# Hybrid backbone: the order of work on VectorE and ScalarE before retention in layer 2, and PSUM banks 6 and 7 for the Fourier result

### Which function is being tuned?

```python
aq, ak, av, rq, rk, rv, rgf, rgb, fu = split_proj(a_lat @ w_in)
q = axial_rope(rms_norm(split_heads(aq, ATT_Q_HEADS), q_g), row_tab, col_tab)
k = axial_rope(rms_norm(split_heads(ak, ATT_KV_HEADS), k_g), row_tab, col_tab)
...
lq = rope_rotate(lq, *t_tab)          # retention queries
lk = rope_rotate(lk, *t_tab)          # retention keys
...
def head_group_norm(o, g):
    mu = jnp.mean(o, axis=-1, keepdims=True)
    var = jnp.mean(jnp.square(o - mu), axis=-1, keepdims=True)
    y = (o - mu) * lax.rsqrt(var + EPS)
    return y.reshape(o.shape[0], o.shape[1], -1) * g.astype(jnp.float32)
...
def fourier_mix(u, w):
    ...
    y = jnp.fft.fft2(uf, axes=(1, 3), norm='ortho').real
    return jnp.einsum('blgc,gcd->blgd', y, w.astype(jnp.float32)).reshape(b, l, FOURIER_WIDTH).astype(u.dtype)
...
m_lat = jnp.concatenate([att_lat, ret_lat, four_lat], axis=-1) @ w_out
```

### What was edited?

In layer 2 ScalarE takes the root of the mean squares two units earlier (in unit 8, ahead of that unit's weight rounding). VectorE does the retention query rotations in unit 9, right after the root, then `qk` of tiles 0 and 1; the retention key rotations and the centring at unit 12; and `qk` of tiles 2 to 5 last. In layer 1 the centring is part of unit 17, which leaves its place in the order as it was. In both layers the Fourier result for latent tokens goes to PSUM banks 6 and 7 instead of psA, and its high and low parts are formed as two pieces of 512 columns. VectorE's low pieces and the low parts of the first attention queries are placed in the first two retention tiles; TensorE waits for the low parts only ahead of the first retention transpose, which writes bank 6. In layer 1 the context's Fourier result is formed before that of the latent tokens.

```diff
@@ -725,6 +725,11 @@
             link(nc.scalar.activation(lgt[:, 1, 0:8], lgt[:, 0, 0:8], ACT.Exp, scale=-1.0))
             nc.scalar.activation(lgt[:, 2, 0:8], lgt[:, 1, 0:8], ACT.Ln, bias=1.0).then_inc(S["prep_e"], 1)
 
+        def qk_root(l):
+
+            act.wait_ge(S["qk_var"], l + 1)
+            nc.scalar.activation(srt[:, :, :], ssq[:, :, :], ACT.Sqrt).then_inc(S["qk_sqrt"], 1)
+
         def prep_tables(l):
             act.wait_ge(S["prep_lg"], 4 * l + 4)
             act.wait_ge(S["tmp_in"], 96 * (l + 1))
@@ -809,6 +814,8 @@
                             nc.scalar.activation(dst, src, ACT.Silu if g == 3 else ACT.Copy).then_inc(S["p_ready"], 1)
                 if l and u == 0:
                     norm_root(4)
+                if l and u == 8:
+                    qk_root(l)
                 hi_static(u0 + u + 2)
                 if l and u < 2:
                     for k in range(4 * u, 4 * u + 4):
@@ -817,9 +824,8 @@
                     prep(l)
                 if u == 2:
                     prep_tables(l)
-                if u == 9:
-                    act.wait_ge(S["qk_var"], l + 1)
-                    nc.scalar.activation(srt[:, :, :], ssq[:, :, :], ACT.Sqrt).then_inc(S["qk_sqrt"], 1)
+                if l == 0 and u == 9:
+                    qk_root(l)
 
             if l == 0:
                 act.wait_ge(S["rk_ready"], NL)
@@ -857,13 +863,14 @@
                     q = slice(64 * g, 64 * g + 64)
                     nc.scalar.activation(qs[q, b % 2, g, :, :], qT[q, :, b * P:(b + 1) * P], ACT.Copy).then_inc(S["qb_hi"], 1)
 
+            n_items = 8 * TT[l]
+            if l == 0:
+                act.wait_ge(S["y_ready"], 1)
+                nc.scalar.activation(Ahi[:, 6:8, LAT:COLS], psB[:, 0:512].rearrange("p (a b) -> p a b", a=2), ACT.Copy).then_inc(S["y_hi"], 1)
             query_hi(0)
-            n_items = 8 * TT[l]
-            act.wait_ge(S["y_ready"], 2 * l + 1)
-            nc.scalar.activation(Ahi[:, 6:8, 0:LAT], psA[:, :].rearrange("p (a b) -> p a b", a=2), ACT.Copy).then_inc(S["y_hi"], 1)
-            if l == 0:
-                act.wait_ge(S["y_ready"], 2)
-                nc.scalar.activation(Ahi[:, 6:8, LAT:COLS], psB[:, 0:512].rearrange("p (a b) -> p a b", a=2), ACT.Copy).then_inc(S["y_hi"], 1)
+            act.wait_ge(S["y_ready"], l + 2)
+            for c in range(2):
+                nc.scalar.activation(Ahi[:, 6 + c, 0:LAT], (ps6, ps7)[c][:, :], ACT.Copy).then_inc(S["y_hi"], 1)
 
             def retention(s):
                 if 1 <= s < TT[l] + 1:
@@ -1268,11 +1275,22 @@
                 rotate(Pr[:, t, 0:256], 4, rope[:, t, 2, :], rope[:, t, 3, :], 1, "rk_ready")
 
 
-            work = {2: [(prep_gains, l)], 5: [(prep_masks, l)] + ([(fourier_copy, 0)] if l == 0 else []), 6: [(q_squares, t) for t in (0, 1, 2)], 7: [(q_squares, t) for t in (3, 4, 5)], 9: [(k_squares,)],
-                    11: [(qk_roots,), (qk, 0)], 12: [(qk, 1)], 13: [(qk, 2)], 14: [(qk, 3)], 15: [(qk, 4)],
-                    16: [(qk, 5), (rq, 0)], 17: [(rq, 1), (rq, 2), (rq, 3)]}
+            def centre(t):
+
+                v = Pr[:, t, 256:512].rearrange("p (h d) -> p h d", h=4)
+                dve.wait_ge(S["p_ready"], evac_index[l, 2, t])
+                link(V.tensor_reduce(vm[:, t, :], v, axis=AX, op=ALU.add, negate=True), "v_sum")
+                V.scalar_tensor_tensor(out=v, in0=bc(vm[:, t, :], 2, [P, 4, HD]), scalar=1.0 / HD, in1=v, op0=ALU.mult, op1=ALU.add)\
+                    .then_inc(S["v_ready"], 1)
+
             if l == 0:
-                work = {u: [w for w in ws if w[0] is not rq] for u, ws in work.items()}
+                work = {2: [(prep_gains, l)], 5: [(prep_masks, l)] + [(fourier_copy, 0)], 6: [(q_squares, t) for t in (0, 1, 2)], 7: [(q_squares, t) for t in (3, 4, 5)],
+                        9: [(k_squares,)], 11: [(qk_roots,), (qk, 0)], 12: [(qk, 1)], 13: [(qk, 2)], 14: [(qk, 3)], 15: [(qk, 4)],
+                        16: [(qk, 5)], 17: [(centre, t) for t in range(NT)]}
+            else:
+                work = {2: [(prep_gains, l)], 5: [(prep_masks, l)], 6: [(q_squares, t) for t in range(NT)], 8: [(k_squares,)],
+                        9: [(qk_roots,)] + [(rq, t) for t in range(NL)] + [(qk, 0), (qk, 1)],
+                        12: [(rk, t) for t in range(NL)] + [(centre, t) for t in range(NT)], 14: [(qk, t) for t in (2, 3, 4, 5)]}
             for u in range(2, UP):
                 if l == 0:
                     if u in (8, 12, 16):
@@ -1284,17 +1302,6 @@
                         mod_unit(S["mod_used"], w - MOD0, w - 8, w % 4, modraw[:, w % 2, :], maccs[w // 4 % 2])
                 for f, *args in work.get(u, []):
                     f(*args)
-            if l:
-                for t in range(NL):
-                    rk(t)
-
-            for t in range(NT):
-                v = Pr[:, t, 256:512].rearrange("p (h d) -> p h d", h=4)
-                dve.wait_ge(S["p_ready"], evac_index[l, 2, t])
-                link(V.tensor_reduce(vm[:, t, :], v, axis=AX, op=ALU.add, negate=True), "v_sum")
-                V.scalar_tensor_tensor(out=v, in0=bc(vm[:, t, :], 2, [P, 4, HD]), scalar=1.0 / HD, in1=v, op0=ALU.mult, op1=ALU.add)\
-                    .then_inc(S["v_ready"], 1)
-
             def states(e0, e1):
 
                 for e in range(e0, e1):
@@ -1319,10 +1326,15 @@
 
             V.tensor_scalar(Zs[:, 1, :, FL:LAT], zb[:, :, LAT - FL:0:-1], -1.0, None, ALU.mult).then_inc(S["zb_evac"], 1)
             states(8, NST_E)
-            dve.wait_ge(S["y_hi"], 2 * l + 1)
-            V.tensor_tensor(Alo[:, 6:8, 0:LAT], psA[:, :].rearrange("p (a b) -> p a b", a=2), Ahi[:, 6:8, 0:LAT], ALU.subtract).then_inc(S["y_lo"], 1)
-            if l == 0:
-                dve.wait_ge(S["y_hi"], 2)
+
+            def y_low(c):
+
+                dve.wait_ge(S["y_hi"], 3 * l + (2 if l == 0 else 1) + c)
+                V.tensor_tensor(Alo[:, 6 + c, 0:LAT], (ps6, ps7)[c][:, :], Ahi[:, 6 + c, 0:LAT], ALU.subtract).then_inc(S["y_lo"], 1)
+
+            def y_context():
+
+                dve.wait_ge(S["y_hi"], 1)
                 V.tensor_tensor(Alo[:, 6:8, LAT:COLS], psB[:, 0:512].rearrange("p (a b) -> p a b", a=2), Ahi[:, 6:8, LAT:COLS], ALU.subtract).then_inc(S["y_lo"], 1)
 
             def query_lo(b, g):
@@ -1335,9 +1347,8 @@
             n_items = 8 * TT[l]
 
             def retention(s):
-                if s == TT[l] - 1:
-                    query_lo(0, 0)
-                    query_lo(0, 1)
+                if l == 0 and s == 0:
+                    y_context()
                 if s < TT[l]:
                     t, r = s, l * NT + s
                     dve.wait_ge(S["sc_ready"], r + 1)
@@ -1346,6 +1357,9 @@
                     for d in range(2):
                         V.tensor_tensor(md_at(t, d).rearrange("p (s n) -> p s n", s=2), pair[t % 2][:, :].rearrange("p (s n) -> p s n", s=2)[:, :, 0:256],
                                         decay[:, d, :, :].rearrange("p (s q) n -> p s (q n)", s=2), ALU.mult).then_inc(S["md_ready"], 1)
+                if s < 2:
+                    y_low(s)
+                    query_lo(0, s)
                 if 1 <= s < TT[l] + 1:
                     t, r = s - 1, l * NT + s - 1
                     g = gst[:, t % 3]
@@ -1774,17 +1788,18 @@
             pe.wait_ge(S["za_evac"], l + 1)
             pe.wait_ge(S["zb_evac"], l + 1)
             pe.wait_ge(S["prep_wd"], 2 * l + 2)
-            for c in range(2):
-                for s in range(2):
-                    last = mm(psA[:, c * 512:(c + 1) * 512], WCS[:, s, c, :], Zs[:, s, c, :], start=(s == 0), stop=(s == 1))
-            last.then_inc(S["y_ready"], 1)
             if l == 0:
                 pe.wait_ge(S["zc_evac"], 2)
                 for c in range(2):
                     for s in range(2):
                         last = mm(psB[:, c * 256:(c + 1) * 256], WCS[:, s, c, :], Zc[:, s, c, :], start=(s == 0), stop=(s == 1))
                 last.then_inc(S["y_ready"], 1)
-            pe.wait_ge(S["y_lo"], 2 * l + (2 if l == 0 else 1))
+            for c in (1, 0):
+                if c == 0:
+                    pe.wait_ge(S["st_ready"], (l + 1) * 4 * NST_E)
+                for s in range(2):
+                    last = mm((ps6, ps7)[c][:, :], WCS[:, s, c, :], Zs[:, s, c, :], start=(s == 0), stop=(s == 1))
+            last.then_inc(S["y_ready"], 1)
 
             n_items = 8 * TT[l]
 
@@ -1794,6 +1809,8 @@
                     tc = slice(t * P, (t + 1) * P)
                     if t >= 2:
                         pe.wait_ge(S["md_ready"], 2 * (r - 1))
+                    if l == 0 and t == 1:
+                        pe.wait_ge(S["y_lo"], 1)
                     for h in range(4):
                         q = slice(64 * (h % 2), 64 * (h % 2) + 64)
                         c0 = 512 * (h % 2) + P * (h // 2)
@@ -1823,6 +1840,8 @@
                 if 3 <= s < TT[l] + 3:
                     t, r = s - 3, l * NT + s - 3
                     pe.wait_ge(S["ro_ready"], r + 1)
```

(2 more changed lines are left out.)

### What did one profiled run look like?

One profiled execution on the slowest core, in us unless ns is written; L12 is line 12 of the kernel. 1 busy time (PEld: TensorE's weight loads), 2 busy tenths in 40 slices (PEclk: granted clock), 3 DMA queues, 4 the chain that ended last, 5 costly groups with the idle time before them and its releaser, 6 DMA issues.

```text
span 1708.5 us, 23030 instructions
## 1 busy us (share of the span) xinstructions
PE 1609.2 (94%) x8800; PEld 1368.0 (80%) x8800; DVE 1046.6 (61%) x1479; ACT 588.8 (34%) x949; POOL 587.2 (34%) x324
## 2 busy tenths in 40 slices
PE   6899989989999999999999988997999799999998
PEld 2788878978888888888888877886898688888887
DVE  5779856867765867666466776297554544444442
ACT  4522435652532121221212344243662432322321
POOL 1326661012333222233222553346003344444442
PEclk9899998989999999999999999999899899999999
DMA  9333111105333434344343422221002233323332
GB/s 324 108 123 111 50 44 50 51 7 154 95 97 124 123 109 138 99 130 142 96 127 99 148 87 76 72 87 38 1 1 74 62 92 94 98 89 95 98 99 86
DMA packets 168653, 162.33 MB, mean 95 GB/s; under 512 B 6624, under 2 KB 132208, under 8 KB 168560
## 3 DMA queue, kind: packets, MB, share of 16 engines
q1 hardware_dynamic: 168560, 161.02, 30.6%
HBM read 158.90 MB, written 2.10 MB: 94 GB/s over the span
## 4 chain that ended last, share of the span: by engine, by line
PE 70%; DVE 13%; issue 8%; ACT 5%; DMA 2%; POOL 1%; SPq 1%; DVEq 0%; POOLq 0%; ACTq 0%
PE psA L1912 26%; PE psB L1912 25%; PE ps L1884 2%; DVE Ab L1424 2%; DVE macc L1032 1%; DVE scr L1228 1%; PE psA L1697 1%; PE psA L1698 1%; PE psA L1699 1%; PE psB L1697 1%; PE psB L1698 1%; PE psB L1699 1%; DVE Alo L1082 1%; PE psS L1699 1%; PE psS L1698 1%
## 5 line engine op out<-in xcount | busy, mean ns | idle before, releaser
L525 POOL TENSOR_TENSOR Wlo<-raw,Whi 128x1024 fp32r<-128x1024 f32 x158 | 384.3, 2432 | 829.8 <-ACT Whi L663 829.8
L663 ACT ACTIVATE Whi<-raw 128x1024 fp32r<-128x1024 f32 x181 | 191.4, 1059 | 633.5 <-PE psB L1912 277.8
L1424 DVE TENSOR_TENSOR Ab<-Tb 128x512 f32<-128x512 f32 (+2 forms) x68 | 167.9, 2469 | 176.1 <-ACT Tb L922 176.0
L1912 PE MATMUL psA<-Ahi,Whi 128*128 128x512 f32 (+1 forms) x432 | 138.6, 363 | 11.5 <-issue 5.1
L1912 PE MATMUL psB<-Ahi,Whi 128*128 128x512 f32 (+1 forms) x424 | 135.2, 362 | 2.6 <-POOL Wlo L529 2.3
L1912 PE MATMUL psA<-Ahi,Wlo 128*128 128x512 f32 (+1 forms) x432 | 137.6, 361 | 0.0
L1912 PE MATMUL psA<-Alo,Whi 128*128 128x512 f32 (+1 forms) x432 | 136.9, 359 | 0.0
L1912 PE MATMUL psB<-Ahi,Wlo 128*128 128x512 f32 (+1 forms) x424 | 134.9, 361 | 0.0
L1912 PE MATMUL psB<-Alo,Whi 128*128 128x512 f32 (+1 forms) x424 | 134.3, 360 | 0.0
L1204 DVE SCALAR_TENSOR_TENSOR X<-psB,modT,X 128x256 f32<-128x256 f32 (+1 forms) x104 | 67.1, 664 | 107.6 <-PE psB L1912 107.5
L1912 PE MATMUL psA<-Hhi,Whi 128*128 128x512 f32 (+1 forms) x368 | 117.4, 361 | 14.3 <-DVE X L1204 12.9
(11 more groups left out here) (331 smaller groups left out, 3543.0 us busy)
## 6 DMA issues: line engine op xcount, KB each, us to landing
raw<-in_w_ff_dram SPq DMA_DIRECT2D x135, 512.0 KB, 4.1
modraw<-in_w_mod_dram SPq DMA_DIRECT2D x72, 512.0 KB, 4.2
raw<-in_w_in_dram SPq DMA_DIRECT2D x36, 512.0 KB, 3.7
modst<-in_w_mod_dram SPq DMA_DIRECT2D x16, 512.0 KB, 5.9
raw<-in_w_out_dram SPq DMA_DIRECT2D x16, 512.0 KB, 4.3
modat<-in_w_mod_dram SPq DMA_DIRECT2D x8, 512.0 KB, 3.8
macc<-in_w_ff_dram SPq DMA_DIRECT2D x5, 512.0 KB, 3.6
modraw<-in_dft_lat_dram SPq DMA_DIRECT2D x8, 257.0 KB, 3.7
```

The source lines that it names most:

```text
L525: nc.gpsimd.tensor_tensor(Wlo[:, s, :], raw[:, s, :], Whi[:, s, :], ALU.subtract).then_inc(S["lo_done"], 1)
L663: nc.scalar.activation(whis[slot], raws[slot], ACT.Copy).then_inc(S["hi_done"], 1)
L1424: V.tensor_tensor(Ab[:, k % 2, c0:c1], Tb[:, k % 2, c0:c1], Tb[:, k % 2, c0:c1], ALU.mult).then_inc(S["h_full"], 1)
L1912: last = mm(dst[:, c0:c1], wt, x[:, i, c0:c1], start=f, stop=e)
```

### What were the times without the change?

| what | value |
|---|---|
| median of 3 runs (lowest, highest) | 1720.36 us (1719.24, 1743.6) |
| the profiled execution, its own time | 1710.32 us |
| span of the profiled execution | 1708.5 us |
| TensorE matmul busy | 1609.2 us, 94% |
| VectorE busy | 1046.6 us, 61% |
| ScalarE busy | 588.8 us, 34% |
| GpSimd busy | 587.2 us, 34% |
| chain that ended last, by engine | PE 70%, DVE 13%, issue 8%, ACT 5%, DMA 2% |
| mean granted TensorE clock | 0.977 of full speed |

### Did it help?

Faster: a run takes 0.94% less time than it did.

The median went from 1718.44 us (12 runs, 1710.54 to 1743.6) to 1701.37 us (12 runs, 1699.49 to 1706.19). The ratio is 0.9906 with a 95% interval of 0.9881 to 0.9930, so the change makes the kernel about 1% faster; the medians are 17.1 us apart. The profiled executions lie closer together, at 1708.5 and 1701.4 us of span.

What follows compares the result with a forecast made beforehand. TensorE was taken to bound the kernel, held up by VectorE at the entry to retention. Removed waits of 13.7 us, less 1 us per layer and 1.7 us for later waits, left 10 us: 1710 us, range 1703 to 1719 us.

Steps and rivals of the forecast that it cites:

- the rotations and the centring of layer 2: Layer 2 retention entry: TensorE's waits of 4.0 us for key rotation and 1.4 us for centred values nearly all go.
- 10 us for the removed waits: Whole kernel: removed TensorE waits sum to 13.7 us; after what is given back, 10 us or 0.6% is left.
- what the first tiles give back: First retention tiles: moved subtractions delay masked scores; 2.1 us slack hides most, 1 us charged per layer.
- later waits on loads or VectorE: Later in the kernel: such waits take up part of the gain, 1.7 us.
- the wait at the last tile: Last retention tile: low queries make products wait 2.5 us for masked scores in both layers together; moving them removes it.
- The feared loss: Layer 2: attention tiles 2 to 5 end some 8 us after the projection, transposes wait, time about 1724 us.

### Why was the prediction right and wrong?

**The main cause of the measured gain** is that TensorE no longer stands still ahead of retention: 13.7 us of such waits became 0.8 us. That pays in two ways of similar size. The first is the length of the waits. Among runs whose mean granted clock is 0.975 or more, the kernel before has a median of 1710.6 us (22 of 53 runs) and the kernel after one of 1701.4 us, 9.2 us less. A little of this is still clock, since these runs of before have a median clock of 0.977 and those of after 0.979. At an equal clock of 0.977 the medians are 8.6 us apart (8 and 3 runs), at 0.978 they are 7.1 us apart (7 and 3 runs), and the two profiled spans differ by 7.1 us as well. So the waits are worth 7 to 9 us. The rest of the 17.9 us between the overall medians of 1719.3 and 1701.4 us, 9 to 11 us, is clock. In 31 of 53 runs the kernel before has a mean clock of 0.959 to 0.974 and a median of 1724.3 us; the kernel after has no such run in 25.

**What brings the low clock.** It goes with the 2.75 us that TensorE waited in layer 1 for the low part of the Fourier result. The kernels that keep it (the kernel before, the one with the new order of layer 2 alone, the one with all of layer 2's part alone) have a low mean clock, under 0.975, in 46 of 77 runs. The kernels without it have none in 44. With a wait put back there into the changed kernel, 2.0 us long, 4 of 12 runs had a clock of 0.967 to 0.973 and took 1711.8 to 1719.4 us, beside 1704.2 us for the other eight. With the low queries of layer 1 moved back alone, none of 7 runs did. The length of a wait does not decide it by itself: with the Fourier result in banks 6 and 7 and the old order of layer 2, TensorE still waited 4.0 us for the retention keys in layer 2, and none of 12 runs had a low clock. One execution with a low clock is seen in a profile, in the kernel with the order of layer 2 alone: right behind the 2.75 us wait the granted clock was 0.51 over 21 us of retention, that is 1.2 GHz, and the sixteen products of a tile took 3.67 us instead of 2.00. The Trainium skill (TensorE: Matmul & The Clock Gate, Part 1: The HAM clock gate, "What's actually happening") says that the clock is gated by how busy TensorE has been recently, and that the watching runs freely, without regard to when a kernel starts. By that rule one program can meet it in different phases, and the runs agree: the same kernel has mean clocks from 0.959 to 0.979.

**Right: the rotations and the centring of layer 2.** The prediction read 4.0 and 1.4 us of waiting off the trace and expected nearly all to go, because VectorE would reach this work earlier. Both waits are gone, VectorE finished 5.2 us ahead of the transposes, and taking the new order out of the whole change cost 5.6 us (1707.0 against 1701.4 us).

**About right in size, if a little high: 10 us for the removed waits.** The prediction summed 13.7 us and gave 3.7 us back. In the traces 13.7 us became 0.8 us, and other waits around retention grew by 3.5 us net (transposes of retention, the context's transform, the key-value products): 9.4 us. Of that 7.1 us were left at the end of this pair, and the runs say 7 to 9 us. Restoring layer 1's Fourier path costs 2.9 us in runs of high clock, close to its 2.75 us wait; putting a wait of 2.0 us back costs 2.8 us.

**Only partly right: what the first tiles give back.** Between the second tile's masked scores and its product lay a slack of 2.1 us, and it was expected to hide most of the subtractions that moved there, at a price of 1 us per layer. They used it up in layer 2, and a subtraction that takes 0.69 us alone took 2.22 us there beside GpSimd's work. TensorE waited just 0.8 us for masked scores, all of it in layer 2. The larger return came later, where the prediction had 1.7 us for later waits on loads or VectorE: the transposes at the end of retention waited 2.4 us more for VectorE and GpSimd. Not all of it need come from the moved work, since with the new order of layer 2 alone the same waits were 1.2 us longer than before. The low queries were rightly read as the cause of the wait at the last tile, since it came back with 1.16 us when they were put back. But removing that wait was worth nothing measurable in layer 1 (1701.3 us with it, 1701.4 us without).

**Wrong: the time, 1710 us with a range of 1703 to 1719 us, against 1701.4 us.** The step that failed is that the waits were taken off the median one for one, and TensorE's clock was put at nothing. The base of 1720.36 us was sound by itself: later medians of the kernel before are 1718.4 and 1719.3 us. But the waits were read from an execution that took 1710.32 us, and the three measured times reached from 1719.24 to 1743.6 us. The gap of 10 us stood in the prediction's own table, and nothing was made of it. It was the clock: more time at half speed than in the profiled execution. The change removed these executions as well, so the missing term measured 9 to 11 us, where the term for the waits was 1 to 3 us too large. That the 10 us taken from the profiled 1710.32 us would have given 1700.3 us, close to the result, is in part luck.

**The feared loss did not come.** The prediction's way to a slower kernel was that attention's last tiles end after the projection. They ended 5.2 us before TensorE's first transpose.

**A first explanation that fell.** In the first pair of traces, the changed kernel's lead is 4.3 us at 471 us and 0.3 us at 1021 us, so it looked as if the gain of layer 1 was taken up by its MLP. The kernel without layer 1's part refuted that, since it was 9 us slower. Leads of single executions differ from one to the next: the first transposes of layer 2 start at 1149.75 us in the trace of before, at 1149.55 us in the first trace of the changed kernel and at 1143.00 us in the trace of its repeat. One part of that difference is a wait named "issue" near 810 us, 6.6 us in the first of these two and 4.8 us in the repeat.

**Open.** Only one execution of low clock was profiled, and it is of the kernel with the order of layer 2 alone. Where the lowest runs (0.959 to 0.965, up to 1739.7 us) lose the rest of their time was not seen; the 21 us at half speed explain some 10 us, not 29. That it is clock is likely from the size: as an estimate, a mean clock of 0.959 means 2 x 0.041 x 1738 = 143 us at half speed, 64 us more than the 79 us by the same working for 0.977, and 64 us at half speed cost 32 us. Why a wait of 2.0 us brings the low clock less often (4 of 12) than 2.75 us (46 of 77) was not tried with other lengths, and the difference may be chance. Whether layer 2's 3.0 us wait for its Fourier low part had a share in the clock is not told apart either: without it and with layer 1 as before, 7 of 12 runs still had a low clock, but no kernel kept it and left out the one of layer 1.

### What carries over to other kernels?

If the profiled execution is shorter than the measured median by more than its own scatter, first ask which executions the profile did not catch, and put each run's time beside its granted clock. In this kernel and two variants an idle of 2.75 us of TensorE went with a low clock in 46 of 77 executions. In the kernel before, these took about 14 us more than the others, several times the idle's own length. Compare kernels at equal clock, or a part of the clock is counted as the waits. Add such a wait to the sum with its length, and widen the forecast downwards when a change removes it; and judge where a gain goes by repeated runs with the part taken out, not by the offset of one pair of traces.

### What was not expected of the hardware?

- The same wait of 2.75 us, ahead of the same instructions, was followed in one execution by 21 us at a clock of 0.51. In another the clock was 0.93 over 25 us, which is 3.5 us at half speed (0.07 x 2 x 25). TensorE's row was 93% busy in both (23.25 and 23.31 of 25 us), so the busy column does not tell the two executions apart; the number of matmuls done does (127 and 198).
- The "issue" wait near 810 us, in kernels that have the same program there, was between 2.4 and 6.6 us in the eight traces, and between 4.8 and 6.6 us in two of the same kernel.
- One run of the changed kernel took 6680.89 us at a mean granted clock of 0.23, nearly four times as long as the others. It was not profiled, and nothing here shows why.
